# Key rope tile loaded once, exchanged query halves copied by ScalarE, and one gate product moved within its group

**Trace summary.** How to read it: one execution, slowest core, us unless ns; L and a number is a source line. 1 busy time by engine, 2 the same in 40 slices (tenths; PEclk the granted TensorE clock), 3 DMA queues, 4 the chain that set the end, 5 groups by cost and what they waited for, 6 DMA issues and landing times. The chain is left out here.

```text
span 3466.4 us, 44868 instructions
## 1 busy us (share of the span) xinstructions
PE 3378.4 (97%) x16862; PEld 2801.5 (81%) x16862; DVE 1678.3 (48%) x3091; ACT 1423.4 (41%) x2495; POOL 671.0 (19%) x488
## 2 busy tenths in 40 slices
PE   7999999999899999999999999999999999999999
PEld 6788888877688888788787878888788888887887
DVE  4899999636555565521313232332323415555311
ACT  5233323243266676510325545445554234455200
POOL 4221212111201111033221111110102113332231
PEclk9999999999999999999999999999999999999999
DMA  4323333376421211443423232322322544333532
GB/s 130 91 83 97 96 85 100 98 209 215 150 58 38 57 44 38 137 140 103 134 82 109 80 121 76 122 69 88 106 79 88 188 155 119 106 110 113 187 97 66
DMA packets 431990, 369.41 MB, mean 107 GB/s; under 512 B 73640, under 2 KB 367272, under 8 KB 431776
## 3 DMA queue, kind: packets, MB, share of 16 engines
q1 hardware_dynamic: 346336, 272.14, 27.2%
q10 hardware_dynamic: 85440, 94.39, 7.8%
HBM read 238.70 MB, written 127.75 MB: 106 GB/s over the span
## 5 line engine op out<-in xcount | busy, mean ns | idle before, releaser
L875 PE MATMUL ef_ring<-ef_hhi,ef_whi 128*128 128x512 f32 x744 | 298.4, 401 | 2.1 <-issue 1.0
L2724 ACT ACTIVATE eow_w1raw<-of_ring 128x512 f32<-128x512 f32 x218 | 126.8, 596 | 407.9 <-PE of_ring L3113 405.7
L877 PE MATMUL ef_ring<-ef_hhi,ef_wlo 128*128 128x512 f32 x744 | 290.8, 391 | 0.0
L876 PE MATMUL ef_ring<-ef_hlo,ef_whi 128*128 128x512 f32 x744 | 290.7, 391 | 0.0
L401 POOL TENSOR_TENSOR ef_wlo<-ef_wraw,ef_whi 128x1024 fp32r<-128x1024 f32 x30 | 88.4, 2947 | 501.6 <-ACT ef_whi L450 501.6
L875 PEld LDWEIGHTS ef_ring<-ef_hhi,ef_whi 128*128 128x128 f32 x744 | 140.3, 189 | 43.1 <-issue 15.2
L2943 DVE SCALAR_TENSOR_TENSOR of_state<-of_state,of_small,of_tv 128x256 f32<-128x256 f32 x64 | 56.1, 877 | 242.1 <-ACT of_tv L2786 240.0
L512 ACT ACTIVATE ef_stage<-ef_ring 128x512 f32<-128x512 f32 x93 | 55.3, 594 | 274.8 <-PE ef_ring L877 274.6
L877 PEld LDWEIGHTS ef_ring<-ef_hhi,ef_wlo 128*128 128x128 f32 x744 | 140.0, 188 | 30.3
L876 PEld LDWEIGHTS ef_ring<-ef_hlo,ef_whi 128*128 128x128 f32 x744 | 140.4, 189 | 27.0
L3787 PE MATMUL mh_pf<-mh_v,mh_pp 128*128 128x258 f32 x736 | 162.0, 380 | 0.0
(11 more groups left out here) (616 smaller groups left out, 9449.8 us busy)
## 6 DMA issues: line engine op xcount, KB each, us to landing
of_wraw<-o_w_in SPq DMA_DIRECT2D x53, 512.0 KB, 3.9
ef_wraw<-e_w_in SPq DMA_DIRECT2D x29, 512.0 KB, 4.2
s_tmo<-eow_w1raw ACTq DMA_DIRECT2D x48, 256.0 KB, 2.3
ow_raw<-s_yt SPq DMA_DIRECT2D x18, 512.0 KB, 5.5
ow_raw<-o_w_out SPq DMA_DIRECT2D x16, 512.0 KB, 5.2
s_uc<-ef_stage ACTq DMA_DIRECT2D x24, 256.0 KB, 2.6
ef_ut<-s_uc SPq DMA_DIRECT2D x16, 384.0 KB, 4.1
s_za<-ef_stage ACTq DMA_DIRECT2D x24, 256.0 KB, 2.2
```

Of the source, the lines that this page charges most:

```text
L875: pe.matmul(out, ah, hhi[:, f, tc], start=(f == 0), stop=False)
L876: pe.matmul(out, ah, hlo[:, f, tc], start=False, stop=False)
L877: mm = pe.matmul(out, al, hhi[:, f, tc], start=False, stop=(f == KT - 1))
L2724: act.activation(stage[i % 4][:, :], ring[i % 3][:, :] if i else start.first, func, scale=GK ** -0.5 if name == "q" else 1.0).then_inc(eva ...
```

**Old kernel.**

| | before |
|---|---|
| median of 3 runs | 3469.14 us (3467.7 to 3470.84) |
| profiled execution, its own time | 3468.03 us |
| span of that execution | 3466.4 us |
| TensorE (PE) busy | 3378.4 us, 97% |
| TensorE weight loads (PEld) | 2801.5 us, 81% |
| VectorE (DVE) busy | 1678.3 us, 48% |
| ScalarE (ACT) busy | 1423.4 us, 41% |
| GpSimd (POOL) busy | 671.0 us, 19% |
| mean DMA rate | 107 GB/s |

**Computes.**

```python
def _rope(x, cos, sin):
    half = x.shape[-1] // 2
    x1, x2 = x[..., :half], x[..., half:]
    return jnp.concatenate([x1 * cos - x2 * sin, x1 * sin + x2 * cos], axis=-1)

def _mla(c_q, c_kv, k_rope, q_norm, w_uq, kv_norm, w_ukv):
    q = (_rms(c_q, q_norm) @ w_uq).reshape(bsz, L, MLA_HEADS, MLA_NOPE + MLA_ROPE)   # 8 heads, 128 + 64
    q_nope, q_rope = q[..., :MLA_NOPE], q[..., MLA_NOPE:]
    ...
    q_rope = _rope(q_rope, cos[:, None, :], sin[:, None, :])
    k_rope = _rope(k_rope, cos, sin)
    ...
    s = (einsum(qn, k_nope) + einsum(qr, k_rope)) * MLA_SCALE

# odd layer, GLA branch, per direction d
pre = lr[:, :, d] @ w_gate2[d] + gate2_b[d]
lg = jax.nn.log_sigmoid(pre) / GATE_TAU      # then summed along each chunk
```

**Modification.** The `ks` tile goes: the one `kr` tile now holds the 64 rotary key columns and below them the same columns with halves exchanged, and `attention` loads its two parts from there. The exchanged rotary queries are no longer projected: the weights are laid out so that a group's lower and upper 64 rows are the two halves of a pair of heads, ScalarE copies each half to the other 64 partitions with a sign, and VectorE multiplies and adds as before. `gates(h, 5)` moves from ahead of its projection group to the middle of it. The eight pieces at the end of `even_front` are split behind the last groups rather than between them.

```diff
-    tiles += [("kr", E_CQ + QL + KVL), ("ks", E_CQ + QL + KVL)]
+    tiles += [("kr", E_CQ + QL + KVL)]
...
-                        parts = [(slice(64 * a, 64 * a + 64), slice(col, col + 64)) for a in range(2)]
-                    elif kind == "ks":
-                        parts = [(slice(32 * a, 32 * a + 32), slice(col + 32 * (1 - a % 2), col + 32 * (1 - a % 2) + 32)) for a in range(4)]
+                        parts = [(slice(0, 64), slice(col, col + 64)), (slice(64, 96), slice(col + 32, col + 64)), (slice(96, P), slice(col, col + 32))]
...
                 for k in range(KT):
-                    done = catch_up(NG - 5 + k // 2, done)
+                    done = catch_up(NG if k > 1 else NG - 1, done)
...
-                    for x, src in enumerate((wr, wsw)):
-                        sp.dma_start(rraw[p % 2][:, x, :, :], src[:, :, p * P:(p + 1) * P]).then_inc(rw_in[p % 2], 16)
+                    for x in range(2):
+                        for a in range(2):
+                            at = 64 * x + 32 * a
+                            sp.dma_start(rraw[p % 2][:, :, at:at + 32], wr[p, x, a]).then_inc(rw_in[p % 2], 16)
...
-                    for a in range(2):
-                        sp.dma_start(qrr[64 * a:64 * a + 64, :], d["qr"][h * ROPE:(h + 1) * ROPE, :]).then_inc(qr_in, 16)
+                    for x in range(2):
+                        at = h // 2 * P + 64 * x + 32 * (h % 2)
+                        for a in range(2):
+                            sp.dma_start(qrr[64 * a + 32 * x:64 * a + 32 * x + 32, :], d["qr"][at:at + 32, :]).then_inc(qr_in, 16)
...
+                def rope_swap(x):
+
+                    i = roped[x]
+                    act.wait_ge(rope_mm, i + 1)
+                    if i >= 2:
+                        act.wait_ge(rope_done, i - 1)
+                    for a in range(2):
+                        of, to = slice(64 * (1 - a), 64 * (2 - a)), slice(64 * a, 64 * (a + 1))
+                        act.activation(r2[i % 2][to, :], ring[slot[x] % 3][of, :], ACT.Copy, scale=sign[of, :]).then_inc(swap_done, 1)
...
-                    for b, to in enumerate((r1[u], r2[u])):
-                        dve.wait_ge(rope_mm, 2 * i + b + 1)
-                        if i >= 2:
-                            dve.wait_ge(rope_done, i - 1)
-                        tt(by_position(to[:, :], c), by_position(ring[slot[x + (b,)] % 3][:, :], c), table(b, c), ALU.mult).then_inc(rope_mul, 1)
+                    dve.wait_ge(swap_done, 2 * i + 2)
+                    if i >= 2:
+                        dve.wait_ge(rope_done, i - 1)
+                    tt(by_position(r1[u][:, :], c), by_position(ring[slot[x] % 3][:, :], c), table(0, c), ALU.mult).then_inc(rope_mul, 1)
+                    tt(by_position(r2[u][:, :], c), by_position(r2[u][:, :], c), table(1, c), ALU.mult).then_inc(rope_mul, 1)
...
-                    for b in range(2):
-                        free(x + (b,))
-                        sums(ring[slot[x + (b,)] % 3][:, :],
-                             [((rhi[p % 2][:, b, k, :], rlo[p % 2][:, b, k, :]), (chi[:, k, cut(c)], clo[:, k, cut(c)])) for k in range(3)]).then_inc(rope_mm, 1)
+                    free(x)
+                    sums(ring[slot[x] % 3][:, :],
+                         [((rhi[p % 2][:, k, :], rlo[p % 2][:, k, :]), (chi[:, k, cut(c)], clo[:, k, cut(c)])) for k in range(3)]).then_inc(rope_mm, 1)
...
-                        if r in (0, 1, 4, 5):
+                        if r in (0, 1, 4):
...
                     group(n, (0, KT // 2))
+                    if r == 5:
+                        gates(h, 5)
```

More of the change, by code:

```diff
@@ L443, in w_hi @@
                 def w_hi(k):
-                    act.wait_ge(w_in, 16 * (k + 1 + {"kr": 1, "ks": 4}.get(tiles[k][0], 0)))
+                    act.wait_ge(w_in, 16 * (k + 1 + (2 if tiles[k][0] == "kr" else 0)))
                     if k >= 2:
@@ L481, in store @@
                         return
-                    to, first = {"za": (d["za"], 8), "zb": (d["zb"], 16), "c": (d["q2"], 24), "kr": (d["q2"], 24), "ks": (d["q2"], 24)}[kind]
+                    to, first = {"za": (d["za"], 8), "zb": (d["zb"], 16), "c": (d["q2"], 24), "kr": (d["q2"], 24)}[kind]
                     act.dma_start(to[(k - first) * P:(k - first + 1) * P, c * 512:(c + 1) * 512], src[:, :]).then_inc(out_done[n % 4], 16)
@@ L1285, in attention @@
     for x in opening:
[L1286 to L1289, removed]
+        ring_items.append(x)
+        if x[0] != "r":
             proj.append(x)
@@ L1320, in attention @@
             r1, r2 = ([o_.sb(f"{x}{u}", [P, 512]) for u in range(2)] for x in ("r1", "r2"))
-            rraw = [o_.sb(f"rraw{u}", [P, 2, 3, P]) for u in range(2)]
-            rhi, rlo = ([o_.sb(f"{x}{u}", [P, 2, 3, P], F32R) for u in range(2)] for x in ("rhi", "rlo"))
+            rraw = [o_.sb(f"rraw{u}", [P, 3, P]) for u in range(2)]
+            rhi, rlo = ([o_.sb(f"{x}{u}", [P, 3, P], F32R) for u in range(2)] for x in ("rhi", "rlo"))
         qrr = s.sb("qrr", [P, T])
@@ L1337, in attention @@
         rw_in = [s.sem(f"rw_in{u}") for u in range(2)]
-        pj_mm, ph_done, pl_done, rope_mm, rope_mul, rope_done = (
-            s.sem(x) for x in ("pj_mm", "ph_done", "pl_done", "rope_mm", "rope_mul", "rope_done"))
+        pj_mm, ph_done, pl_done, rope_mm, sign_set, swap_done, rope_mul, rope_done = (
+            s.sem(x) for x in ("pj_mm", "ph_done", "pl_done", "rope_mm", "sign_set", "swap_done", "rope_mul", "rope_done"))
         rope_out = [s.sem(f"rope_out{u}") for u in range(2)]
@@ L1348, in attention @@
         wn = d["w_uq_nope"].rearrange("(k p) n -> p k n", p=P)
-        wr = d["w_uq_rope"].rearrange("(k p) n -> p k n", p=P)
-        wsw = d["w_uq_swap"].rearrange("(k p) n -> p k n", p=P)
+        wr = d["w_uq_rope"].rearrange("(k p) (q a x i) -> q x a p k i", p=P, a=2, x=2, i=32)
+        sign = st[0][:, 0:1]
         wkv = d["e_w_ukv"].rearrange("(k p) n -> p k n", p=P)
@@ L1439, in _ @@
                 sp.wait_ge(hlo_done, 1)
-                sp.dma_start(kr2[:, :, :], d["q2"][KC * P:(KC + 2) * P, :].rearrange("(x p) t -> p x t", p=P)).then_inc(kr_in, 16)
+                for a in range(2):
+                    sp.dma_start(kr2[64 * a:64 * a + 64, :, :], d["q2"][KC * P:(KC + 1) * P, :].rearrange("(x p) t -> p x t", x=2)).then_inc(kr_in, 16)
                 rope_weights(2)
@@ L1489, in rope_low @@
                     if p >= 2:
-                        pool.wait_ge(rope_mm, 6 * (p - 1))
-                    pool.tensor_tensor(rlo[u][:, :, :, :], rraw[u][:, :, :, :], rhi[u][:, :, :, :].bitcast(F32), ALU.subtract).then_inc(rlo_done, 1)
+                        pool.wait_ge(rope_mm, 3 * (p - 1))
+                    pool.tensor_tensor(rlo[u][:, :, :], rraw[u][:, :, :], rhi[u][:, :, :].bitcast(F32), ALU.subtract).then_inc(rlo_done, 1)
                 def key_split(i):
@@ L1501, in query_split @@
                     t = slice(LP, T) if long else slice(0, LP)
-                    pool.wait_ge(qr_in, 32 * (h + 1))
+                    pool.wait_ge(qr_in, 64 * (h + 1))
                     if h:
@@ L1554, in rope_high @@
                 def rope_high(p):
-                    act.wait_ge(rw_in[p % 2], 32 * (p // 2 + 1))
+                    act.wait_ge(rw_in[p % 2], 64 * (p // 2 + 1))
                     if p >= 2:
-                        act.wait_ge(rope_mm, 6 * (p - 1))
-                    act.activation(rhi[p % 2][:, :, :, :], rraw[p % 2][:, :, :, :], ACT.Copy).then_inc(rhi_done, 1)
+                        act.wait_ge(rope_mm, 3 * (p - 1))
+                    act.activation(rhi[p % 2][:, :, :], rraw[p % 2][:, :, :], ACT.Copy).then_inc(rhi_done, 1)
+                def rope_swap(x):
[3 more added lines that the diff above has]
+                        act.wait_ge(rope_done, i - 1)
+                    for a in range(2):
+                        of, to = slice(64 * (1 - a), 64 * (2 - a)), slice(64 * a, 64 * (a + 1))
+                        act.activation(r2[i % 2][to, :], ring[slot[x] % 3][of, :], ACT.Copy, scale=sign[of, :]).then_inc(swap_done, 1)
                 def project_high(x):
@@ L1597, in _ @@
                 value_high(0)
+                act.wait_ge(sign_set, 3)
+                rope_swap(opening[2])
                 rope_high(1)
                 latent_high(2)
-                for x in opening[2:]:
+                for x in opening[3:]:
                     if x[0] == "r":
+                        rope_swap(x)
                         if x[1] in (0, 1) and x[2] == 0:
@@ L1646, in key_rope @@
                     t = cut(c)
-                    dve.wait_ge(kr_in, 16)
+                    dve.wait_ge(kr_in, 32)
                     for x in range(2):
@@ L1697, in gated @@
                     tt(y[m % 3][:, :], o[:, 0:256], zb[m % 3][:, :], ALU.mult).then_inc(y_done, 1)
+                dve.memset(sign, 1.0).then_inc(sign_set, 1)
+                dve.wait_ge(sign_set, 1)
+                for a in (0, 96):
```

(3 more changed lines are left out.)

**Forecast.** The prediction took TensorE (97% busy) to bound the kernel and summed 10.5 us (front), 12 (opening of attention) and 15.5 (odd layer) to 38 us, giving 3431 us, 8 in 10 between 3418 and 3445.

**Effect.** New time over old: 0.9902, so faster.

| | before | changed |
|---|---|---|
| median | 3469.15 us (3467.7 to 3470.84, 4 runs) | 3434.85 us (3431.97 to 3438.22, 4 runs) |
| ratio | | 0.9902, 95% interval 0.9889 to 0.9914 |
| profiled execution, its own time | 3468.03 us | 3431.97 us |
| span of that execution | 3466.4 us | 3430.4 us |
| PE busy | 3378.4 us (x16862) | 3339.8 us (x16682) |

The kernel is 34.3 us faster by the medians, 36.0 us by the two spans. TensorE issues 180 matmuls fewer (72 and 108), as the diff says.

A forecast was written before the change was run, and what follows sets the result against it.

The forecast's parts named there:

- three gains: Front 10.5 us, opening of attention 12 us and odd layer 15.5 us, each in a stretch that TensorE paces.
- Odd layer: Twelve matmuls now come before the gate product: about 10.4 us of waiting goes, about 5 with the clock, 15.5 us gained.
- Front stage: Three matmul groups go, 16.3 us; TensorE's idle time at the end grows from 1.02 to about 5.5 us; net 10.5 us.
- Opening of attention: Twelve groups of nine matmuls go, 24.5 us, but VectorE bounds the pitch; first maximum about 14 us sooner, less 2: 12 us.
- a delay early: Opening of attention: ScalarE's two half copies add delay early; no separate size given.
- The 2 us for the weights' four loads: Opening of attention: weights in four loads of short rows may land later, so 2 us is taken off the 14.
- The turn of VectorE: Opening of attention: VectorE's three operations and the buffer-freeing store bound a group at about 2.35 us; TensorE needs 2.04.

**Why the prediction was right, and where its sizes were off.**

The forecast was 3431 us; the time is 3434.85 us, inside the range, and each of its three gains is there. Part of the closeness is luck: in the two traces, 1.0 us of the gain was there before any changed work and 3.9 us came in `glu`, which the prediction did not count, while the last stage lost 1.8 us. The main cause of the gain of 34.3 us is shown part by part: the sixth gate product moved alone saves 18.5 us (3452.35 against 3470.83 us), the exchanged queries copied by ScalarE alone 13.3 us (3457.54), and the single key tile alone 10.2 us (3460.6). Each of these carries an interval of 4 to 5 us to each side.

**Odd layer: forecast 15.5 us, trace 15.2.** The step said that TensorE waited 12.6 us in four places for VectorE and lost about 5 us more to the clock behind them. With the product in the middle of its group, 12 matmuls later, 2.1 us of waiting are left. The clock loss in the odd front was 5.1 us before and is none now. Three of the four waits had a drop of 1.7 us behind them; the third and shortest, 2.3 us, had none. Moving the product alone gave 15.7 us in its trace. This part was right in mechanism and size.

**Front stage: forecast 10.5 us, trace 9.6.** The step said that three groups go (16.3 us) and that the pieces for the next stage and the last store, no longer covered, leave TensorE idle for about 5.5 us with a slower clock behind. The idle time is 6.1 us and the clock is 0.69 over the 8 us behind it, 2.5 us; the forecast left only about 1.3 us for the clock (16.3 less 4.5 of added idle time less 10.5). And 1.0 of the 9.6 us is not the change's: in the kernel before, the clock fell once at 160 to 170 us (0.83 over 10 us), far ahead of the removed groups. Without it the stage gives 8.5 us. That the last store holds the stage's end was right, but it is not alone: issued about 7 us sooner, it lets the next stage start only 0.74 us sooner, as VectorE's last split ends right ahead of it. With all pieces ahead of the last eviction the wait is still 5.7 us, because the pieces pass through four buffers and wait for their loads, and the store leaves no sooner.

**Opening of attention: forecast 12 us, trace 9.1 over the whole of attention.** That VectorE and not TensorE paces it was right, and so was a delay early: VectorE began its first group 12.6 us into the stage, not 10.2. Nine matmuls fewer in each of twelve groups are 24.5 us, and they brought the first maximum only 11.2 us nearer to the stage's start (the forecast had 14, less 2 for the loads of the weights); when GpSimd's split of the third pair's weights was taken out of TensorE's way, the maximum stayed where it was to 0.4 us. Three terms were mis-sized. The 2 us for the weights' four loads were not borne out: ScalarE waited for them once, 0.6 us. The turn of VectorE was put at 2.35 us a group; the last nine groups took 23.6 us, 2.62 each: about 3.3 us for each of the first three, with GpSimd busy for 10.68 of 11 us beside them, and 2.3 for the rest. And nothing was taken off behind the first maximum. There TensorE waited 4.2 us for the first probabilities where it had waited 1.8, and ran at 0.66 of its clock over the next window of 10 us, where the kernel before showed 1.00; 2.5 us went back between the maximum and the first value product.

VectorE's longer turn has a source in the change itself. Before, both multiplications read PSUM and only the addition had two inputs in SBUF. Now the second multiplication has two SBUF inputs as well, and just these two stretch beside GpSimd, to 2.27 and 1.67 us from 0.68 and 0.69, while the one that reads PSUM keeps its 0.68 us. A kernel in which one GpSimd instruction of 1.01 us was moved beside a second multiplication that had run alone showed it directly: that multiplication took 1.49 us in place of 0.68, and ended 0.55 us behind GpSimd. The Trainium skill, page "SBUF — State Buffer", section "SBUF: two separate sides", says that a VectorE instruction with two SBUF inputs and a GpSimd instruction that reads SBUF share one exclusive pair of ports, which the one that starts first has for its whole instruction. The traces agree with that rule. What the whole stretch would cost without GpSimd's work no run here shows.

**What the prediction did not have.** `glu` gained 3.9 us that nobody asked for: two of its waits are smaller (8.3 us at the first matmul of attention, from 10.6; 0.5 us for the second weights, from 1.8), one is larger (4.8 us, from 4.0), and it lost less to the clock. With the key tile alone it gained 2.0 us, with the other two parts alone 1.8 and 1.3 us. Its cause stays open; the kernel with the gate product moved has `glu` and all ahead of it as in the kernel before, so at least its 1.3 us are how executions differ. The last stage lost 1.8 us: behind a wait of 2.4 us the clock fell in the changed kernel (0.84 over 10 us) and did not in the one before (2.3 us, 1.00). No instruction of that stage differs. But all five traces with the gate product moved show this drop and none of the three without it does, so a link with the change is not ruled out, and the cause stays open. These two and the three sizes above make the sum: 9.6 + 3.9 + 9.1 + 15.2 - 1.8 = 36.0 us, the difference of the spans; the medians differ by 34.3 us.

**What to carry to other kernels.**

Where TensorE is at its peak, removed matmuls are worth their time only until the next engine's turn: 72 matmuls (16.3 us) gave 8.5 us and 108 (24.5 us) about 9, because their neighbours had used them as cover. A wait in the middle of a stream of matmuls can cost more than its length: moving one tiny product by 12 matmuls, with nothing removed, took away 10.9 us of waiting and 5.1 us of slower clock, and gave the largest share. When VectorE takes over an operand from PSUM to SBUF, look at what GpSimd does in that stretch.

**What the runs showed of the hardware.**

Over a window of 10 us, a drop of TensorE's clock behind a wait mostly showed as 0.83 to 0.84 (1.7 us lost) or 0.66 (3.4 us lost). In the odd layer it was 1.7 us or none behind waits of 1.3 to 3.6 us, and 3.4 us behind one of 4.2 us. A longer wait did not always cost more: the front stage's end, with waits of 5.7 and 6.1 us in two kernels, lost 1.7 and 3.4 us over 714 to 724 us. Whether a wait of 2.3 or 2.4 us is followed by a drop differs: the third wait for the gate bank, 2.3 us in three kernels, had none behind it in the kernel before and one in the two others. The waits of up to 0.8 us that the moved product left had none in any of five traces.

The four waits for the gate bank lost 5.1, 8.5 and 6.8 us in the kernel before, with the key tile alone and with the queries alone; the last one's odd layer lost 3.4 us more behind waits of 2.2 and 1.3 us elsewhere. Part of the spread between executions may come from this; that is argued, not shown.

A VectorE operation on 128x512 float32 with both inputs in SBUF took 0.68 us with GpSimd idle and 1.49 us when one GpSimd instruction of 1.01 us was moved beside it; with one input in PSUM it kept 0.68 us beside GpSimd.

Two ScalarE copies of 64 partitions by 512 out of PSUM, with a scale for each partition and to the other half of the partitions, take 1.39 us together, where one copy of 128 partitions by 512 takes 0.60:

```profile
883.53 1.39 ACT L1569 ACTIVATE ap_r<-at_ring,at_st 64x512 f32<-64x512 f32 x2
...
893.91 0.60 ACT L1574 ACTIVATE at_vh<-at_ring 128x512 fp32r<-128x512 f32 x1 [3.81 <-PE at_ring L1774]
```
